# Differential attention: both maps' scores on the two row halves of TensorE, exponentials as a step of their own

### What does this kernel compute?

```python
def diff_attention(q, k, v, lam):
    scale = DIFF_HEAD_DIM ** -0.5                       # DIFF_HEAD_DIM = 64
    def block(qb):                                      # 128 queries
        s = jnp.einsum('bqhmd,bkhmd->bhmqk', qb, k, preferred_element_type=jnp.float32) * scale
        p = jax.nn.softmax(s, axis=-1)
        a = p[:, :, 0] - lam * p[:, :, 1]
        return jnp.einsum('bhqk,bkhe->bqhe', a.astype(v.dtype), v)
    return _merge_blocks(lax.map(block, _query_blocks(q)))
...
        k_all = jnp.concatenate([dk, ck_d.reshape(b, n_ctx, DIFF_HEADS, 2, DIFF_HEAD_DIM)], axis=1)
        v_all = jnp.concatenate([dv, cv_d], axis=1)
        y_diff = diff_attention(dq, k_all, v_all, lam)
```

### What was edited?

Both maps' scores are now one step: bank 4 takes map 0's 512 latent keys, bank 5 map 1's, with the matmuls of the two maps alternating between rows 0 to 63 and rows 64 to 127, 256 keys at a time. The scores of the 128 cached keys go to the last 128 columns of banks 6 and 7, behind a wait for all earlier reads of those banks (atready, pvfree); ScalarE copies them to SBUF. VectorE takes the maximum of both maps in one operation, then that of the cached part, then the smaller of the two negated values. The exponentials are a new step EX, which stands behind the turning of the unit before: two over 512 columns, then two over 128, with their sums added afterwards. The turned map is copied in two pieces, and the PV output moves to other columns of bank 7. The modulation steps of layer 0 stand behind S, ahead of EX.

```diff
     for u, (f, hh, t) in enumerate(units):
-        out.append(("S", "diff", u, f, hh, t, 0))
-        out.append(None)
+        out += [("S", "diff", u, f, hh, t, 0), None]
         if u:
             out.append(("TP", "diff", u - 1, *units[u - 1]))
-        out += [("S", "diff", u, f, hh, t, 1), None]
+        out += [("EX", "diff", u, f, hh, t), None]
         if u:
...
-        scores = ps[:, 4:6, :].rearrange("p a c -> p (a c)")
-        turned = ps[:, 6:8, :].rearrange("p a c -> p (a c)")
-        out_pv = ps[:, 7, P:2 * P]
+        scores = ps[:, 4:6, :]
+        turned = ps[:, 6:8, 0:3 * P]
+        turned_at = [(6, 0), (6, P), (6, 2 * P), (7, 0), (7, P)]
+        ctx_scores = ps[:, 6:8, 3 * P:4 * P]
+        out_pv = ps[:, 7, 2 * P:3 * P]
...
                         _, name, u, f, hh, t, m = step
                         slot = (2 * u + m) % 4 if name == "diff" else u % 4
                         if name == "diff":
-                            n = P if t == 4 else NTOK
-                            dst, src = Pm[:, slot, 0:n], scores[:, 0:n]
+                            if u >= 2:
+
+                                act_e.wait_ge(sems["tpready"], count.step("tpready", PLAN.unit["TP", name, u - 2]))
+                            if t < 4:
+                                act_e.wait_ge(sems["sready"], count.step("sready"))
+                                act_e.activation(Pm[:, slot:slot + 2, DEC:NTOK], ctx_scores, ACT.Copy).then_inc(sems["copied"], 1)
+                                act_e.wait_ge(sems["copied"], count.own("copied"))
+                            continue
                         else:
                             n = P if t == 4 else SPAN
                             dst, src = pwin[:, u % 2, 0:n], ps[:, 4 + u % 2, 0:n]
@@ -970,17 +979,38 @@
                         act_e.activation(dst, src, ACT.Exp,
                                          bias=nmax[:, slot:slot + 1], accum_out=esum[:, slot:slot + 1]).then_inc(sems["expd"], 1)
                         act_e.wait_ge(sems["expd"], count.own("expd"))
+                    elif kind == "EX":
+                        _, name, u, f, hh, t = step
+                        slot, n = 2 * u % 4, P if t == 4 else DEC
+                        if u >= 2:
+                            act_e.wait_ge(sems["tpready"], count.step("tpready", PLAN.unit["TP", name, u - 2]))
+                        act_e.wait_ge(sems["nmax"], count.step("nmax", PLAN.unit["S", name, u]))
+                        for h in range(2):
+                            ins = act_e.activation(Pm[:, slot + h, 0:n], scores[:, h, 0:n], ACT.Exp,
+                                                   bias=nmax[:, slot + h:slot + h + 1], accum_out=esum[:, slot + h:slot + h + 1])
+                        ins.then_inc(sems["expd"], 1)
+                        act_e.wait_ge(sems["expd"], count.own("expd"))
+                        if t < 4:
+                            for h in range(2):
+                                ins = act_e.activation(Pm[:, slot + h, DEC:NTOK], Pm[:, slot + h, DEC:NTOK], ACT.Exp,
+                                                       bias=nmax[:, slot + h:slot + h + 1], accum_out=ectx[:, slot + h:slot + h + 1])
+                            ins.then_inc(sems["expd"], 1)
+                            act_e.wait_ge(sems["expd"], count.own("expd"))
                     elif kind == "TP":
                         _, name, u, f, hh, t = step
                         n = P if t == 4 else NTOK if name == "diff" else SPAN
-                        src = turned[:, 0:n] if name == "diff" else ps[:, 6 + u % 2, 0:n]
                         if u >= 2:
 
                             last = u - 2 if name == "diff" else u - u % 2 - 2
                             act_e.wait_ge(sems["pvready"], count.step("pvready", PLAN.unit["PV", name, last]))
                         act_e.wait_ge(sems["tpready"], count.step("tpready"))
-                        dst = AT[:, u % 2, 0:n] if name == "diff" else turned_sb[:, u % 2, 0:n]
-                        act_e.activation(dst, src, ACT.Copy).then_inc(sems["atready"], 1)
+                        if name == "na":
+                            act_e.activation(turned_sb[:, u % 2, 0:n], ps[:, 6 + u % 2, 0:n], ACT.Copy).then_inc(sems["atready"], 1)
+                        elif t == 4:
+                            act_e.activation(AT[:, u % 2, 0:P], turned[:, 0, 0:P], ACT.Copy).then_inc(sems["atready"], 1)
+                        else:
+                            act_e.activation(AT[:, u % 2, 0:3 * P], turned[:, 0, :], ACT.Copy)
+                            act_e.activation(AT[:, u % 2, 3 * P:NTOK], turned[:, 1, 0:2 * P], ACT.Copy).then_inc(sems["atready"], 1)
                         act_e.wait_ge(sems["atready"], count.own("atready"))
...
                     elif kind == "S":
                         _, name, u, f, hh, t, m = step
                         if name == "diff":
-                            slot, src = (2 * u + m) % 4, scores[:, 0:P if t == 4 else NTOK]
-                        else:
-                            slot, src = u % 4, ps[:, 4 + u % 2, 0:P if t == 4 else SPAN]
-                        dve.wait_ge(sems["sready"], count.step("sready", PLAN.unit["S", name, u | 1] if name == "na" else None))
-                        if name == "na" and t < 4:
+                            slot, n = 2 * u % 4, P if t == 4 else DEC
+                            pair = slice(slot, slot + 2)
+                            dve.wait_ge(sems["sready"], count.step("sready", k=1))
+                            part = nmax[:, pair] if t == 4 else nparts[:, 0, :]
+                            dve.tensor_reduce(part, scores[:, :, 0:n], AX_X, ALU.max, negate=True).then_inc(sems["nmax"], 1)
+                            dve.wait_ge(sems["nmax"], count.own("nmax"))
+                            if t < 4:
+                                dve.wait_ge(sems["copied"], count.step("copied"))
+                                dve.tensor_reduce(nparts[:, 1, :], Pm[:, pair, DEC:NTOK], AX_X, ALU.max, negate=True).then_inc(sems["nmax"], 1)
+                                dve.wait_ge(sems["nmax"], count.own("nmax"))
+                                dve.tensor_tensor(nmax[:, pair], nparts[:, 0, :], nparts[:, 1, :], ALU.min).then_inc(sems["nmax"], 1)
+                                dve.wait_ge(sems["nmax"], count.own("nmax"))
+                            continue
+                        slot, src = u % 4, ps[:, 4 + u % 2, 0:P if t == 4 else SPAN]
+                        dve.wait_ge(sems["sready"], count.step("sready", PLAN.unit["S", name, u | 1]))
+                        if t < 4:
                             o = WIN * (t == 3)
                             dve.tensor_tensor(src[:, 0:WIN], src[:, 0:WIN], ebias[(2 * f + hh) % 4][:, o:o + WIN],
                                               ALU.add).then_inc(sems["sadd"], 1)
                             dve.wait_ge(sems["sadd"], count.own("sadd"))
                         dve.tensor_reduce(nmax[:, slot:slot + 1], src, AX_X, ALU.max, negate=True).then_inc(sems["nmax"], 1)
                         dve.wait_ge(sems["nmax"], count.own("nmax"))
-                        if m == 1:
-                            n, slot, r = P if t == 4 else NTOK, 2 * u % 4, u % 4 * 2
-                            dve.wait_ge(sems["expd"], count.step("expd"))
-                            dve.reciprocal(rsum[:, r:r + 2], esum[:, slot:slot + 2]).then_inc(sems["stat"], 1)
+                    elif kind == "EX":
+                        _, name, u, f, hh, t = step
+                        slot, r = 2 * u % 4, u % 4 * 2
+                        pair = slice(slot, slot + 2)
+                        dve.wait_ge(sems["expd"], count.step("expd"))
+                        if t < 4:
+                            dve.tensor_tensor(esum[:, pair], esum[:, pair], ectx[:, pair], ALU.add).then_inc(sems["stat"], 1)
                             dve.wait_ge(sems["stat"], count.own("stat"))
-                            if True:
-
-                                dve.scalar_tensor_tensor(comb_c[:, 0:1], rsum[:, r + 1:r + 2], lam[:, layer, 6:7],
-                                                         esum[:, slot:slot + 1], ALU.mult, ALU.mult).then_inc(sems["chain"], 1)
-                                dve.wait_ge(sems["chain"], count.own("chain"))
-                                dve.scalar_tensor_tensor(Pm[:, slot, 0:n], Pm[:, slot + 1, 0:n], comb_c[:, 0:1],
-                                                         Pm[:, slot, 0:n], ALU.mult, ALU.add).then_inc(sems["comb"], 1)
-                                dve.wait_ge(sems["comb"], count.own("comb"))
+                        dve.reciprocal(rsum[:, r:r + 2], esum[:, pair]).then_inc(sems["stat"], 1)
+                        dve.wait_ge(sems["stat"], count.own("stat"))
+                        n = P if t == 4 else NTOK
+                        dve.scalar_tensor_tensor(comb_c[:, 0:1], rsum[:, r + 1:r + 2], lam[:, layer, 6:7],
```

(59 more changed lines are left out.)

### What does the profiler show before the change?

How to read it: one execution, slowest core, us unless ns; L and a number is a source line. 1 busy time by engine, 2 the same in 40 slices (tenths; PEclk the granted TensorE clock), 3 DMA queues, 4 the chain that set the end, 5 groups by cost and what they waited for, 6 DMA issues and landing times.

```text
span 2087.8 us, 30570 instructions
## 1 busy us (share of the span) xinstructions
PE 1977.0 (95%) x12364; PEld 1790.3 (86%) x12364; DVE 965.8 (46%) x1498; ACT 646.4 (31%) x1100; POOL 591.4 (28%) x278
## 2 busy tenths in 40 slices
PE   3799998999999999999999999999999999999998
PEld 1697886889898999899978988888989899989996
DVE  4799666453544464330262243445344455443122
ACT  3322232333333321222352233333243332213221
POOL 3343311222222232233324332222322222313331
PEclk7999999999999999999999999999999999999999
DMA  7344411012121121112323221111221112211231
GB/s 299 111 138 160 152 71 61 31 51 92 61 71 51 60 100 63 51 61 81 121 91 111 86 72 61 41 42 41 81 72 61 59 53 100 71 41 63 80 111 71
DMA packets 50955, 172.13 MB, mean 82 GB/s; under 512 B 6656, under 2 KB 7296, under 8 KB 50816
## 3 DMA queue, kind: packets, MB, share of 16 engines
q1 hardware_dynamic: 41024, 146.60, 20.8%
q10 hardware_dynamic: 9792, 23.58, 3.2%
HBM read 162.82 MB, written 7.34 MB: 82 GB/s over the span
## 4 chain that ended last, share of the span: by engine, by line
PE 78%; DVE 13%; issue 4%; ACT 2%; DMA 1%; POOL 1%; ACTq 0%; SPq 0%; DVEq 0%; POOLq 0%
PE ps L1597 53%; PE ps L1485 4%; PE ps L1487 4%; PE ps L1486 4%; DVE mixed L1050 3%; PE ps L1671 3%; PE ps L1690 2%; PE ps L1699 1%; PE ps L1709 1%; DVE Pm L1315 1%; DVE nmax L1273 1%; PE ps L1751 1%; DMA raw<-in_wstream 1%; POOL wlo L722 1%; PE ps L1672 1%
## 5 line engine op out<-in xcount | busy, mean ns | idle before, releaser
L722 POOL TENSOR_TENSOR wlo<-raw,whi 128x1024 fp32r<-128x1024 f32 x224 | 561.1, 2505 | 1352.8 <-ACT whi L780 1350.6
L1597 PE MATMUL ps<-bufA,whi 128*128 128x320 f32 x2816 | 544.1, 316 | 5.5 <-DVE z L1435 1.3
L1597 PE MATMUL ps<-bufB,whi 128*128 128x320 f32 x2816 | 541.4, 314 | 7.5 <-DVE vn L1170 4.7
L1597 PEld LDWEIGHTS ps<-bufA,whi 128*128 128x128 f32 x2816 | 445.5, 191 | 15.8 <-issue 11.2
L1597 PEld LDWEIGHTS ps<-bufB,whi 128*128 128x128 f32 x2816 | 443.0, 190 | 17.5 <-issue 12.7
L1597 PE MATMUL ps<-bufA,wlo 128*128 128x320 f32 x1408 | 324.0, 312 | 0.0
L1597 PE MATMUL ps<-bufB,wlo 128*128 128x320 f32 x1408 | 323.1, 311 | 0.0
L780 ACT ACTIVATE whi<-raw 128x1024 fp32r<-128x1024 f32 x224 | 237.5, 1060 | 223.9 <-PE ps L1597 119.8
L1597 PEld LDWEIGHTS ps<-bufA,wlo 128*128 128x128 f32 x1408 | 238.6, 190 | 0.0
L1597 PEld LDWEIGHTS ps<-bufB,wlo 128*128 128x128 f32 x1408 | 237.3, 189 | 0.0
L970 ACT ACTIVATE Pm<-ps,nmax 128x640 f32<-128x640 f32 (+2 forms) x160 | 100.0, 625 | 366.2 <-DVE nmax L1273 328.8
(11 more groups left out here) (206 smaller groups left out, 1916.9 us busy)
## 6 DMA issues: line engine op xcount, KB each, us to landing
raw<-in_wstream SPq DMA_DIRECT2D x224, 512.0 KB, 3.3
stage<-in_wstream SPq DMA_DIRECT2D x32, 512.0 KB, 4.3
stage<-in_w_mod SPq DMA_DIRECT2D x16, 512.0 KB, 15.2
out_y_sample<-X ACTq DMA_DIRECT2D x8, 512.0 KB, 2.7
Pm<-in_rpb ACTq DMA_DIRECT2D x12, 256.0 KB, 2.8
X<-in_x_sample SPq DMA_DIRECT2D x4, 512.0 KB, 10.6
xres<-in_x_sample ACTq DMA_DIRECT2D x4, 512.0 KB, 5.3
xres<-out_y_sample ACTq DMA_DIRECT2D x4, 512.0 KB, 5.2
```

Source lines behind the costliest of these rows:

```text
L722: pool.tensor_tensor(wlo[:, s % SPLITS, :], raw[:, s % RAWS, :], whi[:, s % SPLITS, :].bitcast(F32), ALU.subtract).then_inc(sems["lo"], 1)
L1597: ins = pe.matmul(ps[:, 2 * b + n, 0:HALF], wt[:, cols], src[:, part, base + k, n * HALF:(n + 1) * HALF], start=k == 0 and wt is hi and pa ...
```

### How fast was the old version?

| what | before |
| --- | --- |
| time, median of 3 (lowest to highest) | 2087.37 us (2086.68 to 2088.18) |
| the profiled execution: its time; its span | 2089.91 us; 2087.8 us |
| PE / PEld / DVE / ACT / POOL busy | 95% / 86% / 46% / 31% / 28% |
| mean granted clock of TensorE | 0.977 |
| differential stage, 249.6 to 438 us: PE busy | 176.5 of 188.4 us |
| differential stage, 1260 to 1458 us: PE busy | 194.7 of 198 us |
| PE waits for "ACT Pm L970" in the first stretch | 9.1 us in 6 waits, longest 3.0 |
| the same in the second stretch | 2.3 us in 2 waits, longest 1.7 |
| PE waits for "DVE yb L1295" in the first stretch | 2.7 us in 3 waits, longest 1.5 |
| two parts of filler (24 matmuls) on the chain | 3.72 us |
| one turning of 640 columns, from start to the next work of PE | 0.64 us |
| PV of a latent unit (10 matmuls) on the chain | 1.11 us |
| second stretch, after the wait that ended at 1328.12 us: next scores (1.12 us for the pair of 64x512, as at 1320.81) | start at 1335.62 us |
| a wait of PE ahead of a turning in the neighbourhood stage, at 524.51 us | 1.15 us; the next 320-column matmuls keep their usual time |
| output read, L1295, 128x128, mean | 351 ns |
| reading the sum of an exponential (ACTIVATION_READ_ACCUMULATOR, L970) | 192 ns |

### What did the forecast say?

The prediction took TensorE as the bound of the differential stage: 2087 - 39 (scores) + 48 (new waits) - 20 (old idle time and clock drops) + about 40 (clock behind new waits) gives 2116 us, range 2062 to 2160.

### Faster or slower?

About level: a run takes 0.26% less time than it did.

The changed kernel takes 2080.37 us (median of 9 runs, 2079.31 to 2080.95); the kernel before took 2086.11 us in the same comparison (2084.12 to 2088.18). The ratio is 0.9974, with an interval of 0.9964 to 0.9983. It is faster by 0.26%, or 5.7 us. The prediction was 2116 us, with a range of 2062 to 2160: the time lies in the range, but on the other side of the kernel before.

A forecast was written before the change was run, and what follows sets the result against it.

The forecast's parts named there:

- TensorE's saving: Differential stage scores: a latent unit saves about 1.1 us, a prompt unit 0.4; with 32 and 8 units, 39 us less.
- The wait: Cached-key scores wait for VectorE's output read: about 1.8 us at 24 latent units, 43 us, and some 5 more.
- The old stalls: Differential stage: some 20 us of old idle time and its clock drops vanish, as exponentials no longer hold the second map back.
- the price of the clock: TensorE at half clock behind the new waits: about 3 us per drop, 24 drops 75 us, half of them 38; about 40 taken.
- the sign: Whole kernel against the one before: slower 0.67, faster 0.27, within 0.2% 0.06.

### Why was the prediction wrong?

**TensorE's saving was about right.** The forecast was 39 us, all in the scores. The timeline gives 1.54 us for both maps' scores of a latent unit where there were 2.54, and 0.42 where there were 0.82 for a prompt unit: 32 x 1.0 + 8 x 0.4 = 35 us. The turnings, which the forecast left as they were, took 0.63 us each and now take 0.46 where filler follows them, some 6 us more for the 32 latent units. PE's busy time in the two stages fell from 451.0 to 410.1 us.

**The wait was right, and it is the main cause of how little came of the change.** The forecast was that the cached-key scores would wait until VectorE had read the output of PV, as VectorE does this only after combining the maps of the next unit: 24 waits of 1.8 us and 5 us on top, 48 us. Measured: 23 waits, 45.1 us, nine of them of 1.50 to 1.54 us and the others of 1.67 to 4.29. With only VectorE's order changed, so that the output is read first, the kernel took 2039.02 us instead of 2080.37. And issuing the main scores twice in the changed kernel put 0.86 us more work into each latent unit, 27.5 us in all, and the waits became 22.4 us shorter; the time did not rise. In layer 1, where there are no modulation steps, the stage went from 229.6 to 230.3 us: the saving and the wait nearly cancel.

The wait itself can't simply be dropped: the cached-key scores share bank 7 with the output. The Trainium skill, PSUM — Partial Sum Buffer, section on bank collisions, asks for semaphores by bank and quadrant rather than by address, since two engines on one bank and quadrant at once raise an error even at different columns. No run here shows such a collision; all kept the wait and moved what it waits for.

**The old stalls went as forecast, but mostly for another reason.** The forecast was that some 20 us of stalls and slow clock would vanish. PE stood idle for 23.0 us of the two stages before and for 55.1 us after, 45.1 of them in the new wait, so 13 us of old idle time went, and with it 7 to 12 us that half clock had cost behind those stalls (12 to 17 in all, less some 5 behind waits that both kernels have). The reason given was that the exponentials no longer hold the second map back; the runs show another one for most of it. It was the modulation steps of layer 0, 1.2 to 3.3 us each on VectorE, which stood behind the second map's combining and ahead of the output read and the next maximum. Moved one place earlier in the kernel before, with nothing else changed, they gave 18 us: 2068.09 us. The change moves them too, and this is what makes it faster than the kernel before at all. Without that line the rest of it would be a loss of about 12 us, if the two parts add up; no run has the change without it.

**The step that failed was the price of the clock.** The forecast took one event of the kernel before, a wait of 1.71 us behind which the matmuls ran at half clock and lost about 3 us, and expected the same behind half of 24 waits, for 38 to 40 us. The count was near: the clock fell behind 9 of the 23 waits. The price was not. After 0.56 and 1.90 us of waiting within one unit, 24 filler matmuls took 5.17 us where they take 3.62 at full clock, so that fall cost 1.6 us. Seven others cost as much, and the one behind the longest wait, 4.29 us, a little under 3: some 15 us for the nine, by the filler rows behind them. The whole loss of the changed kernel can be read from the 912 filler matmuls of each layer: start:end, us, busy us of the matmuls and of their weight loads, granted clock, DMA share, GB/s. First the kernel before, then the changed one, then the changed one with its main scores issued twice:

```profile
249.60:494.00 244.40, 150.92 (x912) 139.41 (x912) 0.96 0.18 64
1267.70:1497.30 229.60, 149.18 (x912) 137.67 (x912) 0.97 0.15 50
```

```profile
250.00:484.90 234.90, 153.76 (x912) 143.47 (x912) 0.95 0.19 66
1258.00:1488.30 230.30, 154.19 (x912) 143.88 (x912) 0.95 0.15 50
```

```profile
250.60:475.70 225.10, 143.96 (x912) 133.80 (x912) 1.00 0.20 69
1248.50:1472.40 223.90, 143.97 (x912) 133.81 (x912) 1.00 0.16 51
```

Against 144.0 us at a clock of 1.00, the changed kernel lost 9.8 and 10.2 us, 20 in all. Of these some 5 us belong to two falls behind waits for the copy of the turned map, which the kernel before has as well. The kernel before lost 7.0 and 5.2 us in its filler, 12 in all, and in all of its work at most 17 us, half of the 33 us that it spent at half clock (twice the missing share of the span). So the clock took 3 to 8 us more than before. Set right, the sum reads: 2086 for the kernel before, 35 and 6 less for scores and turnings, 45 more for the wait, 13 less for old idle time, 3 to 8 more for the clock, which gives 2080 to 2085 us; 2080 was measured. Of the 36 us between forecast and measurement the clock falls behind the new waits, 40 forecast and 15 measured, are by far the largest part. They do not turn the sign alone: with 15 in place of 40 the forecast would have been 2091 us. The rest is in several small terms, the old stalls and their clock (20 to 25 us instead of 20), the wait (45 instead of 48) and the turnings.

How long PE had waited does not tell by itself whether the clock falls. None of the nine waits of 1.50 to 1.54 us was followed by a fall, but five of the 14 longer ones were not either. The two rows here are the 3 us behind two waits of 1.90 us, at 308.85 and at 358.34 us of the changed kernel (granted clock, third number from the end: 0.59 and 1.00); the first of the two units had waited 0.56 us before as well.

```profile
308.90:311.90 3.00, 3.00 (x14) 2.88 (x15) 2.93 (x3) 0.38 (x1) 1.63 (x1) 0.59 0.11 29
358.40:361.40 3.00, 3.00 (x22) 2.88 (x23) 2.87 (x4) 1.45 (x2) 0.83 (x1) 1.00 0.02 5
```

The trace before showed as much: beside the wait of 1.71 us that the forecast took it held one of 1.42 us for the exponential, behind which the granted clock was 1.00, so one event did not price the falls:

```profile
342.91 1.12 PE L1671 MATMUL ps<-KTt,QT 64*128 64x512 f32 x2 [1.42 <-ACT Pm L970]
```

That the clock does take time in the changed kernel shows where TensorE had more to do: with the main scores issued twice the clock was granted in full in both stages (1.00), and the kernel took 2064.83 us, 15.5 us less, with 27.5 us more work. But the kernel before paid 12 to 17 us as well, so little of it counts in the difference. The Trainium skill, TensorE: Matmul & The Clock Gate, Part 1, says that the throttled clock is the default and activity releases it. By that, work put into a wait can pay for itself; the run with the doubled scores agrees.

### What carries over to other kernels?

When two buffers come to share a PSUM bank, look at what the new wait stands behind in the reader's own order: here a read of 0.35 us stood behind a chain of exponentials and combining, and moving it ahead of that chain was worth 41 us. A saving on the bounding engine is worth only what the next wait on that engine leaves of it; doubling the saved work on purpose shows in one run whether it is paid for, if the granted clock is read with it. And when a change carries a small side move along, time that move alone: here it was worth three times the whole change.

### What did the runs show of the hardware?

- Matmuls on rows 0 to 63 and on rows 64 to 127 overlapped just as well when the source issued both of one map and then both of the other: eight instructions of 256 columns in 1.14 us either way. Before, the 512 keys of one map had taken 0.96 us by themselves (1.12 in the rows, 0.96 to the next start). The trace does not tell which map each instruction belongs to, so by what step they are paired stays open. The Trainium skill, TensorEngine Tiling (Array Packing), section Theoretical Speedup, gives up to a factor of 2 where the contracted dimension is at most 64; the trace agrees, with 1.12 us to the next work for both maps and 0.96 for one before, a factor of 1.7.
- More work on TensorE made the program faster: 2064.83 us against 2080.37, at a granted clock of 1.00 against 0.95 in the stage.
- Waits of one length were followed by either clock: behind 1.90 us the granted clock of the next 3 us was 0.59 once and 1.00 once. Behind nine waits of 1.50 to 1.54 us it was 1.00 each time.
